# One more weight slot in the second norm's region, a weight slot freed earlier, and the fox value products moved ahead of two steps, in an 8-core transformer layer

**Trace summary.** How to read it: one execution, slowest core, us unless ns; L and a number is a source line. 1 busy time by engine, 2 the same in 40 slices (tenths; PEclk the granted TensorE clock), 3 DMA queues, 4 the chain that set the end, 5 groups by cost and what they waited for, 6 DMA issues and landing times.

```text
span 602.1 us, 7314 instructions; the slowest of 8 cores (598.3 to 602.1 us)
## 1 busy us (share of the span) xinstructions
PE 574.3 (95%) x3074; PEld 446.0 (74%) x3074; DVE 302.5 (50%) x459; ACT 166.4 (28%) x205; POOL 73.6 (12%) x115
## 2 busy tenths in 40 slices
PE   4799999999999999999999999999999999899984
PEld 2588888888888888888888889987677996433442
DVE  3799755566476465565635236554236744410111
ACT  4433542132132133223122213323233341210100
POOL 0123011111111111111100000007940000000000
PEclk9999999999999999999999999999999999999998
DMA  7999266667666667667843139389998759999992
GB/s 225 326 319 324 110 210 210 225 194 227 227 198 223 210 198 224 221 231 216 236 141 123 70 120 304 127 253 316 324 315 296 247 187 304 330 339 340 344 342 93
DMA packets 26912, 142.49 MB, mean 237 GB/s; under 512 B 3152, under 2 KB 3536, under 8 KB 16640
## 3 DMA queue, kind: packets, MB, share of 16 engines
q1 hardware_dynamic: 18816, 112.66, 57.2%
q0 software_dynamic: 8064, 29.36, 15.5%
HBM read 141.75 MB, written 0.26 MB: 236 GB/s over the span
## 4 chain that ended last, share of the span: by engine, by line
PE 86%; DMA 9%; DVE 2%; SPq 1%; issue 1%; ACT 1%; DVEq 0%; ACTq 0%
PE bank L1067 24%; PE bank L1068 24%; PE bank L1069 23%; PE bank L1198 10%; DMA whi<-in_w_stream 6%; DMA lead<-in_w_stream 3%; PE bank L1208 2%; PE bank L1284 1%; PE bank L1217 1%; PE bank L1255 1%; DVE h L705 1%; PE bank L1266 0%; DVE tmpA L698 0%; PE bank L1363 0%; SPq L381 0%
## 5 line engine op out<-in xcount | busy, mean ns | idle before, releaser
L1067 PE MATMUL bank<-h,whi_lo 128*128 128x512 f32 (+2 forms) x336 | 127.7, 380 | 0.1
L1068 PE MATMUL bank<-h,whi_lo 128*128 128x512 f32 (+2 forms) x336 | 127.8, 380 | 0.0
L1069 PE MATMUL bank<-h,raw_lo 128*128 128x512 f32 x288 | 111.7, 388 | 0.0
L710 DVE SCALAR_TENSOR_TENSOR ada_ring<-ada_ring,c_row 128x1024 f32<-128x1024 f32 x56 | 67.6, 1222 | 77.0 <-DMA ada_ring<-in_ada_t 76.9
L669 DVE TENSOR_TENSOR raw_lo<-raw,whi_lo 128x2048 fp32r<-128x2048 f32 (+1 forms) x33 | 73.4, 2226 | 58.1 <-ACT whi_lo L471 58.1
L471 ACT ACTIVATE whi_lo<-raw 128x2048 fp32r<-128x2048 f32 (+1 forms) x33 | 61.3, 1859 | 100.4 <-DMA raw<-in_w_stream 96.6
L1067 PE MATMUL bank<-hid,whi_lo 128*128 128x512 f32 (+1 forms) x220 | 76.6, 348 | 0.0
L1068 PE MATMUL bank<-hid,whi_lo 128*128 128x512 f32 (+1 forms) x220 | 76.6, 348 | 0.0
L1069 PE MATMUL bank<-hid,raw_lo 128*128 128x512 f32 (+1 forms) x220 | 75.8, 345 | 0.0
L1067 PEld LDWEIGHTS bank<-h,whi_lo 128*128 128x128 f32 x336 | 63.1, 188 | 14.0 <-issue 1.1
L1068 PEld LDWEIGHTS bank<-h,whi_lo 128*128 128x128 f32 x336 | 63.2, 188 | 10.7
(11 more groups left out here) (271 smaller groups left out, 736.3 us busy)
## 6 DMA issues: line engine op xcount, KB each, us to landing
raw<-in_w_stream SPq DMA_DIRECT2D x41, 1024.0 KB, 7.4
ada_ring<-in_ada_t POOLq DMA_DIRECT2D x56, 512.0 KB, 5.0
rawz<-in_w_stream SPq DMA_DIRECT2D x8, 1024.0 KB, 9.9
ada_pro<-in_ada_t SPq DMA_DIRECT2D x7, 1024.0 KB, 13.9
rawx<-in_w_stream SPq DMA_DIRECT2D x6, 1024.0 KB, 10.9
rawy<-in_w_stream SPq DMA_DIRECT2D x6, 1024.0 KB, 11.2
rawh<-in_w_stream SPq DMA_DIRECT2D x6, 1024.0 KB, 24.3
lead<-in_w_stream SPq DMA_DIRECT2D x8, 512.0 KB, 15.6
```

The source lines that it names most:

```text
L710: return dve.scalar_tensor_tensor(out=w_, in0=w_, scalar=1.0, in1=c_row[:, :], op0=ALU.mult, op1=ALU.mult, accum_out=mod[:, at:at + 1])
L1067: pe.matmul(out_, a[0], b[0], start=first, stop=False)
L1068: pe.matmul(out_, a[0], b[1], start=False, stop=False)
L1069: return pe.matmul(out_, a[1], b[0], start=False, stop=last)
```

**Old kernel.**

| what | before |
|---|---|
| time, median of 3 runs (lowest to highest) | 603.47 us (602.93 to 604.19) |
| time of the profiled execution | 603.88 us |
| its span, slowest core (all cores) | 602.1 us (598.3 to 602.1) |
| PE busy | 574.3 us (95%) |
| DVE busy | 302.5 us (50%) |
| ACT busy | 166.4 us (28%) |
| HBM read | 141.75 MB, 236 GB/s over the span |
| chain that ended last, by engine | PE 86%, DMA 9%, DVE 2% |

**Computes.**

```python
for layer in range(DEPTH):
    mod = c_act @ ada_w[layer] + ada_b[layer]
    (sh1, sc1, gt1, sh2, sc2, gt2, sh3, sc3, gt3) = jnp.split(mod, N_MOD, axis=-1)
    h = modulate(rms_norm(x, norm_ffn1[layer]), sh1, sc1)
    x = x + 0.5 * gt1[:, None, :] * swiglu(h, ffn1_w_gate[layer], ffn1_w_up[layer],
                                           ffn1_w_down[layer])
    h = modulate(rms_norm(x, norm_mix[layer]), sh2, sc2)
    x = x + gt2[:, None, :] * hybrid_mixer(h, w_in[layer], forget_bias[layer],
                                           w_branch_a[layer], w_branch_b[layer],
                                           w_out[layer])
    h = modulate(rms_norm(x, norm_ffn2[layer]), sh3, sc3)
    x = x + 0.5 * gt3[:, None, :] * swiglu(h, ffn2_w_gate[layer], ffn2_w_up[layer],
                                           ffn2_w_down[layer])
return rms_norm(x, norm_final)
...
def hybrid_mixer(h, w_in, forget_bias, w_branch_a, w_branch_b, w_out):
    proj = h @ w_in
    ...                      # dilated attention: 3 groups of 4 heads; fox attention: 8 heads
    merged = jax.nn.sigmoid(ga) * y_a + jax.nn.sigmoid(gb) * y_b
    return merged @ w_out
```

**Modification.** Three things are changed. hid2, the inner block of the second feed-forward, is laid over the sigmoid gates sig and the attention output y_own, and leaves the region of h2, the mixer's normed input; that region then holds four weight buffers rawh instead of three. Load 35 gets a buffer of its own, whi0, which is free once the products with the values' weights M_V0 are done (v0_used); whi1 and whi2 are still freed with h2, after the last key and value product. MORE_RAW is rewritten for the 15 buffers, so that loads 36, 37 and 38 now come from the ring. In TensorE's program, values(2) and values(3), the last readers of the fox values where rawv lies, go ahead of the second block of the M_V0 products and of scores(4).

```diff
--- before.py
+++ after.py
@@ -65,7 +65,7 @@
 KV = (M_FK, M_FK + 1, M_FVX, M_FVY, M_K0, M_K12, M_K12 + 1, M_V0, M_V12, M_V12 + 1)
 LOADS = (M_FK, M_FK + 1, M_FVX) + tuple(range(M_FK)) + tuple(m for m in range(M_GB, N_POST) if m != M_FVX)
 RAWS1, HIS1 = 3, 3
-MORE_RAW = (27, 29, 30, 34, 38, 39, 40, 41, 42, 43, 44, 45, 46, 47)
+MORE_RAW = (27, 29, 30, 34, 35) + tuple(range(39, 49))
 
 LEAD = 4
 HALF = T // 2
@@ -151,9 +151,7 @@
         h2 = sb("h2", [P, 2, KC, T], F32R, where=mixed)
         mixed.close()
 
-        hid2 = sb("hid2", [P, FB, OWN], where=post)
-        raw_h = [twice(f"rawh{s}", [P, SLOT], where=post) for s in range(3)]
-        sb("h2_rest", [P, 2 * KC * T - FB * OWN - 3 * SLOT], where=post)
+        raw_h = [twice(f"rawh{s}", [P, SLOT], where=post) for s in range(4)]
         fox_v = ExitStack()
         fv = sb("fv", [P, TB, FOXW], where=fox_v)
         fox_v.close()
@@ -183,8 +181,11 @@
         raw_fox = twice("rawfox", [P, SLOT], where=post)
         cq = sb("cq", [P, 4], where=post)
         mx = sb("mx", [P, 3, 6], where=post)
-        sig = sb("sig", [P, 2, T], where=post)
-        y_own = sb("y_own", [P, 6, OWN], where=post)
+        gates = ExitStack()
+        sig = sb("sig", [P, 2, T], where=gates)
+        y_own = sb("y_own", [P, 6, OWN], where=gates)
+        gates.close()
+        hid2 = sb("hid2", [P, FB, OWN], where=post)
         m_own = sb("m_own", [P, KC, OWN], where=post)
         x_own = sb("x_own", [P, KC, OWN], where=post)
         raw_z = [twice(f"rawz{s}", [P, (SLOT, WIDE)[s]], where=post) for s in range(2)]
@@ -205,7 +206,7 @@
 
         cum_row = x_lo_flat[0:SEL_ROWS, 6 * T:7 * T]
         x_halves = [(x_flat[:, i_ * SLOT:(i_ + 1) * SLOT], x_lo_flat[:, i_ * SLOT:(i_ + 1) * SLOT]) for i_ in range(2)]
-        raw_late = [raw_c, x_halves[0], raw_fox, raw_v] + raw_h + whi_f + [x_halves[1]] + raw_a
+        raw_late = [raw_c, x_halves[0], raw_fox, raw_v, whi_f[0]] + raw_h + whi_f[1:] + [x_halves[1]] + raw_a
         ones, ident = ones_ident[:, 0:P], ones_ident[:, P:2 * P]
 
         raw_landed = [sem(f"raw_landed{s}") for s in range(RAWS1 + 7 + len(MORE_RAW))]
@@ -248,7 +249,8 @@
         raw_all = raw_f + raw_x + raw_y + raw_z + raw_late
         after_h1 = (slot_used, 2 * GU_IT)
         h2_used = (slot_used, N_FFN1 + M_V12 + 2)
-        free_late = [(scores_read, 1), (scores_ready, 4), (scores_read, 4), (pv_done, 4)] + [h2_used] * 6 + [(pv_done, 6)] * 4
+        v0_used = (slot_used, N_FFN1 + M_V0 + 1)
+        free_late = [(scores_read, 1), (scores_ready, 4), (scores_read, 4), (pv_done, 4), v0_used] + [h2_used] * 6 + [(pv_done, 6)] * 4
         raw_index, raw_free, landed_at, turns = {}, {}, {}, [0] * len(raw_all)
         ring = [(0, i) for i in range(RAWS1)]
         for n_ in list(range(LEAD, N_FFN1)) + [N_FFN1 + m for m in LOADS]:
@@ -1411,10 +1413,10 @@
             kv_ready(M_V0)
             values_of(M_V0, 0, (0,), NEAR0, NEAR // P)
             turn_copied(2, 4)
+            values(2)
+            values(3)
             values_of(M_V0, 0, (1,), NEAR0, NEAR // P)
             scores(4)
-            values(2)
-            values(3)
             values_of(M_V0, 0, (2,), NEAR0, NEAR // P)
             scores(5)
             pe.wait_ge(y_copied, 3)
```

**Forecast.** The prediction took the weight stream from about 500 us as the bound. Earlier loads gave 0.8 us, up to 1.3 with a deeper queue, and the fourth slot nothing: 603.5 - 0.9 = 602.6 us, range 601.0 to 604.0.

**Effect.** New time over old: 0.998, so close to no change.

| what | before | after |
|---|---|---|
| time, median of 13 runs each | 603.32 us | 602.39 us |
| ratio to before, 95% interval | | 0.998 (0.9971 to 0.9989) |
| profiled execution: time | 603.88 us | 602.49 us |
| its spans, eight cores | 598.3 to 602.1 us | 595.7 to 600.7 us |
| chain that ended last, by engine | PE 86%, DMA 9%, DVE 2% | PE 92%, DVE 4%, DMA 2% |

The account below looks back on a forecast made before the run.

Parts of the forecast that it names:

- The limit: From about 500 us the weight stream sets the end, so time saved on TensorE does not count.
- Load 34 and load 36: In the hole at 490 to 500 us, load 34 goes out about 3.9 us earlier, 36 3.8 us earlier.
- only moves the hole: Load 34 goes out about 3.9 us earlier but 35 stays at 496.30, so most of this shifts the hole behind 34.
- the first explanation tested here: New buffers without moved values: 35 and 36 go out together and carry the gain, 601.3 to 602.2 us, ratio 0.9965 to 0.998.
- The sum: Loads laid out at about 3.1 us each give 0.8 us, up to 1.3; the total is 603.5 - 0.9 = 602.6 us.
- the holes: Loads 35 and 36 run from about 498.4 to 504.6 us, where 36 before ended near 505.4: 0.8 us gained.
- a better rate of a deeper queue: One slot more per later load may lift the 280 GB/s of 500 to 510 us, raising 0.8 us to 1.3.
- The fourth slot: The fourth rawh slot adds nothing on top, as after 503 us more loads wait than the engines can move.
- TensorE's delay: scores(4) comes 1.8 us later; about 605.2 us if TensorE set the end; chance of over 0.2% slower 0.12.

**Why the prediction was right in its time, and where it was off.**

**The time.** 602.6 us with a range of 601.0 to 604.0 was forecast, a gain of 0.9 us; measured were 602.39 us and a gain of 1.2 us (0.7 to 1.7). The greatest chance, 0.52, was given to a time within 0.2% of before, 0.36 to a faster one; the measured 0.2% lies on the border of the two.

**The cause of the gain** is that the weight stream moves 0.49 MB more per core in the 24 us around the end of the attention (6.20 MB against 5.71), which at the 0.343 MB per us of the saturated stretch is 1.4 us. Two releases bring it about, that of load 34 and that of load 36. With the new buffers alone, so that loads 35 and 36 go out at the same moment but load 34 no earlier, the kernel took 602.70 us beside 602.83 (ratio 0.9995, 0.9982 to 1.0009) and moved 5.83 MB. With the values' products moved alone, so that load 34 goes out 3.8 us earlier but 36 does not, it took 602.52 us beside 602.83 (0.9999, 0.9988 to 1.001) and moved 5.90 MB. With both, and no fourth buffer in the second norm's region, it moved 6.18 MB (ratio 0.9985, 0.9969 to 1.0001). The spans of the eight cores, averaged over all runs that the ratios use, tell the parts apart better: 599.2 us before, 599.0 with the buffers alone, 598.7 with the values moved alone, 598.0 with both and 597.9 for the whole change. So the halves gain 0.2 and 0.4 us and both together 1.2 to 1.3. That this is more than the sum is likely and not certain: the difference of 0.6 us has a standard error of 0.2 to 0.3, and the bytes are of one execution each.

**The limit.** The prediction took the stream for what sets the end, from a chain that ended in a load 33.45 us long, and this was so: before, core 3 spent 73.1 us from the first product of the second feed-forward to the end, where 66.8 us are enough when TensorE never waits.

**Load 34 and load 36.** That 34 would go out 3.9 us earlier, 35 not at all and 36 3.8 us earlier was read from the order of the program and the issue times; the trace has 3.8, 0.0 and 3.5 us.

**That the earlier load 34 "only moves the hole".** For the moved values alone this was right in the main: the ratio is 0.9999, the cores' mean span 0.4 us shorter. As a statement on what each part is worth it misleads, and so did the first explanation tested here, that the new buffers carry the gain without the move. The buffers alone gain 0.2 us in the mean span, which these runs can hardly tell from zero. An issue that gets out earlier is worth something only while the DMA engines have nothing else to do. With the buffers alone load 34 is late, and 36 queues behind 34 and 35. With the values moved alone 36 is late, and the engines run dry behind 35: from 16 to 20 us behind the common point (the start of the transposes of probabilities 2 and 3) their mean share on the eight cores is 0.67, where it is 1.02 with the whole change. The sum had both in it, since it was made from the times at which each load would run.

**The size.** The sum gave 0.8 us for the holes and up to 0.5 more for a better rate of a deeper queue. Of the second term 0.1 us went into the central number. The bytes say 1.4 us, more than both terms' 1.3, and the time says 1.2 us, within 0.7 to 1.7. How it divides between the two terms is open. The mean DMA share of the eight cores in the 24 us went from 0.745 to 0.775, 0.7 us more of busy engines, but this share does not follow the bytes from kernel to kernel: it was 0.765 with the fourth buffer alone, at 5.71 MB, and 0.711 with the values moved alone, at 5.90 MB.

**The fourth slot** was forecast to add nothing on top, and adds nothing that the runs show: alone the kernel took 602.64 us beside 602.83 (0.9997, 0.9987 to 1.0007) and left the bytes of the stretch at 5.71 MB, and the change without it has a mean span of 598.0 us where the whole change has 597.9.

**TensorE's delay** is the step that missed. The prediction let scores(4) come 1.8 us later and held 3.8 us of idle in ten for ample room. On the slowest core the second feed-forward began 3.15 us later. In the traces VectorE does its work in the same order before and after: the biases and the softmax of unit 4, the split of the next weights, unit 5 and only then the copy of v12. The biases moved by 1.78 us and the copy by 1.55, and TensorE waited 2.20 us for that copy where it had waited 0.83. That made 1.55 us, the whole delay on three of the eight cores. On the other five the granted clock fell from 1.00 to 0.50, its lower level of 1.2 GHz, for some 3 us behind the longer wait: the ten products of values(4) took up to 2.47 us instead of 1.35 and the next eight 2.46 instead of 1.87. With scores(4) put back ahead of the delay the wait was 0.83 us, the clock stayed at 1.00 and the feed-forward began at most 0.37 us late, in a kernel with ratio 0.9977 (0.9964 to 0.9989). That the forecast time held all the same is in part luck: what was counted against it was 1.8 us, what came was up to 3.15, and on two of the eight cores TensorE had no wait for the stream left.

The Trainium skill's page "TensorE: Matmul & The Clock Gate" (section "What's actually happening") says that a monitor lowers this clock to half when the engine has been little busy. The traces agree as to the level, 0.50, and show it here only behind the 2.20 us wait: with 0.83 us no core of any kernel lost its clock there.

**What was left of the room.** With the change, the eight cores take 66.9 to 68.2 us from the first product of the second feed-forward to the end, against 66.8 without any wait. Before, they took 70.9 to 73.1. So all but 1.4 us of TensorE's room is used up, on the slowest core all but 0.3. Whether the delay already costs time is nearly open: with scores(4) put back early the ratio is 0.9977 against 0.998, inside the intervals, and the cores' mean span 597.5 us against 597.9, with a standard error of 0.2. That there is little room left is shown: with ten filler products instead of five ahead of the second feed-forward, which start it 2 us later, the kernel took 612.5 us, because the clock of some cores fell to 0.81 or 0.82 for the rest of it, but the cores that kept their clock had a mean span of 598.9 us, 1.0 us more than in the changed kernel.

**What to carry to other kernels.**

In a stream of loads issued in order, list for each load near a hole the event that frees its buffer, and lay the loads one behind the other on the engines' time. Two releases whose gains alone drown in the noise (ratios 0.9995 and 0.9999 here) can be worth a microsecond together, so test them together before dropping either. When work is moved forward on the engine that has room, follow what it pushes back through the programs of the engines next to it, and count a longer wait of TensorE at the lower clock behind it as well: here 1.4 us of added wait became 3.15 us. After such a gain look at the room again: here TensorE waited at most 0.8 us for the stream on any core, none on the slowest, so a stream that is earlier still could bring little. That last is worked out from the traces and not tried.

**What the runs showed of the hardware that was not expected.**

**Two cores of a pair do not gain alike.** In the same 24 us, cores 0, 2, 4 and 6 of the changed kernel moved 6.50 to 6.74 MB and cores 1, 3, 5 and 7 5.66 to 5.86; before, all eight moved 5.52 to 5.88. With scores(4) placed early the ones with more were 0, 3, 5 and 7 (6.38 to 6.60 MB against 5.54 to 5.69), again one of each pair, and in all eight cases the one whose common point lay earlier, counted from its own first instruction. With the values moved alone it was the same (6.10 to 6.29 MB against 5.45 to 5.78). With load 34 late, in the kernel before and with the new buffers alone, no core had more than 6.02 MB. The 2 us in which loads 35 and 36 begin on core 0 and core 1 of the changed kernel (12 or 14 to 18 us behind each core's common point):

```profile
495.73:497.73 2.00, 2.00 (x11) 1.63 (x10) 1.34 (x1) 0.63 (x1) 0.00 (x0) 1.00 0.82 303
497.73:499.73 2.00, 2.00 (x12) 1.59 (x11) 1.97 (x4) 0.77 (x2) 0.00 (x0) 1.00 1.04 438
```

```profile
496.36:498.36 2.00, 2.00 (x11) 1.63 (x10) 1.33 (x1) 0.63 (x1) 0.00 (x0) 1.00 0.37 111
498.36:500.36 2.00, 2.00 (x12) 1.60 (x11) 1.97 (x4) 0.77 (x2) 0.00 (x0) 1.00 1.01 336
```

Core 0 reaches 438 GB/s there, while from 540 to 570 us, where the stream is saturated, every core has 341 to 348 in both kernels. That the two cores of a pair take from one source fits this, and that the one which asks first gets more is an inference from these traces, not tested by itself.

The Trainium skill's "HBM Reference" (section "Specifications (TRN2)") has a pair of cores share its memory, with about 358 GB/s for each when both stream and about 425 for one alone. The saturated 341 to 348 GB/s and the 438 of the early core agree with that within five per cent.

**A longer run of filler products lowered the clock for the rest of the kernel.** With ten filler products of 128x256 instead of five ahead of the second feed-forward (4.54 us on TensorE's timeline instead of 2.38), the granted clock of core 4 was 1.00 up to 533.5 us and 0.82 from there to 590 us, on cores 4 to 7 alike; cores 0 to 3 stayed at 1.00 with the same program. That lies between the two levels of 1.2 and 2.4 GHz. It cost those cores some 11 us (608.6 to 613.4 us beside a mean of 598.9 for the others), and it came in each of seven runs on two or four cores of the second die, while 11 of 13 runs of the kernel with five fillers took 601.25 to 602.89 us. Why it starts there is open; only the fillers differ.

The Trainium skill's "TensorE: Matmul & The Clock Gate" (section "Seeing it yourself") names a current limiter that takes a die to 13/16 of the clock, 0.8125, and the 0.81 to 0.82 of these stretches agrees. That it takes the whole die is not what was measured: in four of the seven runs only two cores of the die ran slower.
